# Order of a block's input projections, with the vector work of its recurrence placed inside one of them

**Profiler page.** How to read it: one execution, slowest core, us unless ns; L and a number is a source line. 1 busy time by engine, 2 the same in 40 slices (tenths; PEclk the granted TensorE clock), 3 DMA queues, 4 the chain that set the end, 5 groups by cost and what they waited for, 6 DMA issues and landing times.

```text
span 3328.8 us, 61772 instructions
## 1 busy us (share of the span) xinstructions
PE 2976.4 (89%) x24632; PEld 2815.9 (85%) x24632; DVE 2033.2 (61%) x2768; ACT 1361.2 (41%) x1917; POOL 173.0 (5%) x287
## 2 busy tenths in 40 slices
PE   2698699799998999999998999849698999999997
PEld 1698688799997888888996999848696999999996
DVE  7774777677656666665445544476556555555445
ACT  1354233333345555554434334412244444444443
POOL 0121012122100000000000000012000000000000
PEclk6798899899999999999998999979898999999999
DMA  9775277688754555554552555400152555554552
GB/s 364 279 255 157 89 231 235 213 298 279 259 183 134 189 186 185 184 190 164 188 179 89 177 164 177 123 2 4 52 177 89 181 185 185 181 189 165 182 184 88
DMA packets 407390, 585.26 MB, mean 176 GB/s; under 512 B 20384, under 2 KB 368672, under 8 KB 389856
## 3 DMA queue, kind: packets, MB, share of 16 engines
q1 hardware_dynamic: 384720, 516.22, 46.8%
q0 software_dynamic: 20480, 67.13, 5.9%
q10 hardware_dynamic: 2064, 0.13, 0.0%
HBM read 581.33 MB, written 2.10 MB: 175 GB/s over the span
## 4 chain that ended last, share of the span: by engine, by line
PE 75%; DVE 13%; DMA 6%; issue 3%; ACT 2%; DVEq 0%; POOLq 0%; ACTq 0%; POOL 0%; SPq 0%
PE bank L415 16%; PE bank L416 16%; PE bank L417 16%; PE bank L422 15%; PE bank L423 8%; DMA late_ring<-w_ada_dram 4%; PE bank L1048 3%; DVE wlo L362 3%; DVE work L1819 2%; PE bank L674 1%; DVE work L1788 1%; DMA ring<-w_ada_dram 1%; ACT whi L355 1%; DVE mats L2204 0%; DVE hraw L715 0%
## 5 line engine op out<-in xcount | busy, mean ns | idle before, releaser
L362 DVE TENSOR_TENSOR wlo<-ring,whi 128x1024 fp32r<-128x1024 f32 x908 | 1085.7, 1220 | 636.3 <-ACT whi L355 635.3
L355 ACT ACTIVATE whi<-ring 128x1024 fp32r<-128x1024 f32 x908 | 943.9, 1054 | 1132.9 <-PE bank L417 742.1
L415 PE MATMUL bank<-hx,whi 128*128 128x256 f32 (+2 forms) x2704 | 781.2, 289 | 66.0 <-DVEq L533 30.2
L416 PE MATMUL bank<-hx,whi 128*128 128x256 f32 (+2 forms) x2704 | 777.2, 287 | 0.0
L417 PE MATMUL bank<-hx,wlo 128*128 128x256 f32 (+2 forms) x2704 | 777.0, 287 | 0.0
L422 PE MATMUL bank<-hx,whi 128*128 128x512 f32 x2112 | 741.9, 395 | 7.4 <-DVE hx L721 7.4
L423 PE MATMUL bank<-hx,wlo 128*128 128x256 f32 x2112 | 592.3, 280 | 0.0
L415 PEld LDWEIGHTS bank<-hx,whi 128*128 128x128 f32 x2704 | 520.9, 193 | 70.8 <-DVEq L533 31.0
L415 PE MATMUL bank<-xs,whi 128*128 128x256 f32 (+1 forms) x1920 | 545.1, 284 | 35.8 <-DVE xs L408 35.2
L416 PE MATMUL bank<-xs,whi 128*128 128x256 f32 (+1 forms) x1920 | 545.3, 284 | 0.0
L417 PE MATMUL bank<-xs,wlo 128*128 128x256 f32 (+1 forms) x1920 | 545.1, 284 | 0.0
(11 more groups left out here) (269 smaller groups left out, 2676.8 us busy)
## 6 DMA issues: line engine op xcount, KB each, us to landing
ring<-w_in_dram SPq DMA_DIRECT2D x136, 1024.0 KB, 5.4
ring<-w_up_dram SPq DMA_DIRECT2D x88, 1024.0 KB, 5.0
ring<-w_down_dram SPq DMA_DIRECT2D x88, 1024.0 KB, 4.8
ring<-w_gate_up_dram SPq DMA_DIRECT2D x88, 1024.0 KB, 5.0
late_ring<-w_ada_dram POOLq DMA_DIRECT2D x256, 256.0 KB, 4.1
ring<-w_ada_dram SPq DMA_DIRECT2D x32, 1024.0 KB, 7.5
ring<-w_o_dram SPq DMA_DIRECT2D x16, 1024.0 KB, 5.0
ring<-w_out_dram SPq DMA_DIRECT2D x16, 1024.0 KB, 5.2
```

What stands on the lines that cost most here:

```text
L355: nc.scalar.activation(half_of(whi, u, h, n), ring[:, u % PLAN[phase][3], h * n // 2:(h + 1) * n // 2], ACT.Copy)\
L362: nc.vector.tensor_tensor(half_of(wlo, u, h, n), ring[:, u % PLAN[phase][3], h * n // 2:(h + 1) * n // 2], half_of(whi, u, h, n).bitcast(F ...
L415: nc.tensor.matmul(out_ap, a[0], b[0], start=start, stop=False, **kw)
L416: nc.tensor.matmul(out_ap, a[0], b[1], start=False, stop=False, **kw)
```

**Starting point.**

- time before: 3329.79 us
- the profiled execution's own time: 3330.51 us
- its span: 3328.8 us
- TensorE matmul busy: 2976.4 us (89%)
- VectorE busy: 2033.2 us (61%)
- ScalarE busy: 1361.2 us (41%)
- GpSimd busy: 173.0 us (5%)
- mean DMA rate: 176 GB/s

**Task.**

```python
z = n @ w_in                                   # n: (1, 272, 2048), 16 meta tokens ahead of 256
y_conv = short_conv_group(z[..., :3072], conv_w)
y_rwkv = rwkv7_group(z[..., 3072:], ...)       # r, k, v (1024 each), wd (96), ad (96), gd (256)
mix = concatenate([y_conv, y_rwkv]) @ w_out

def short_conv_group(zc, conv_w):
    gate_b, gate_c, hx = split(zc, 3)
    return gate_b * causal_dwconv(gate_c * hx, conv_w)     # width 3

def rwkv7_group(zr, ...):
    zr = token_shift(zr, mu)
    log_w = -exp(-0.5) * sigmoid(w0 + tanh(wd) @ w_decay_up)
    a = sigmoid(a0 + ad @ a_up)
    g = sigmoid(gd) @ g_up
    kk = k * k_k, in 16 heads of 64
    kk = kk / max(sqrt(sum(kk * kk over the head)), 1e-12)
    k = k * (1 + (a - 1) * k_a)
    y = rwkv7_scan(r, exp(log_w), k, v, -kk, kk * a)        # in chunks of 64 tokens in the kernel
    return (group_norm(y) * ln_w + ln_b + bonus) * g
```

**Modification.** The stream's order becomes `rkv`, `lora`, `conv2`. The four turns of `conv2` are written out, and after each of their 48 quarters every engine may do a piece of the scan's preparation (`beside_conv2(k)`). The key norm is summed per head onto 16 partitions by a selecting matrix (`pick`), its root and inverse are taken there, and a product with repeated columns of the identity spreads it back. Decay sums, centring and blends come in pieces. The weights of the two low-rank products go to ring slot 3 ahead of `conv2`'s weights; the convolution's results are built in `yconv` itself. The stages `rkv` and `lora` end without a meeting. The zeroed operands of the scan's first chunk are set after `conv2`, on VectorE and GpSimd.

```diff
-          ("conv2", 4, 6, 3, 1), ("rkv", 3, 8, 4, 1), ("lora", 1, 4, 4, 2),
+          ("rkv", 3, 8, 4, 1), ("lora", 1, 4, 4, 2), ("conv2", 4, 6, 3, 1),
...
+        squares = sb("squares", [P, KW, NT], at=xs_at)
...
+        Ep0 = sb("Ep0", [P, KW, META])[:]
...
+        per_head = yconv[0:RH, KW - 1, :]
+        blend = yconv[:, KW - 2, :]
...
+        def pick_heads(j):
+            return const("pick")[:, 14 - 2 * j:14 - 2 * j + RH]
...
-            phase("conv2", halves_of("conv2", w2, lambda s: s * W, UNIT))
...
-            sp.wait_ge(*free[2])
-            sp.dma_start(ring[0:LORA, 2, 0:W], A["w_decay_up_2"]).then_inc(lora_landed, 16)
-            sp.dma_start(ring[0:LORA, 2, W:2 * W], A["a_up_2"]).then_inc(lora_landed, 16)
             sp.wait_ge(*free[3])
+            sp.dma_start(ring[0:LORA, 3, 0:W], A["w_decay_up_2"]).then_inc(lora_landed, 16)
+            sp.dma_start(ring[0:LORA, 3, W:2 * W], A["a_up_2"]).then_inc(lora_landed, 16)
+            phase("conv2", halves_of("conv2", w2, lambda s: s * W, UNIT))
+            sp.wait_ge(loraup_tiles, 2 * KW)
             sp.dma_start(weights(3, 2, W), feature_major(A["g_up_2"])).then_inc(gate_landed, 16)
-            free[2], free[3] = (loraup_tiles, 2 * KW), (gate_tiles, KW)
+            free[3] = (gate_tiles, KW)
...
+                    if between:
+                        between(quarter)
...
-            linear("conv2", lambda s: (hx, NT, False), free=lambda i, q: pe.wait_ge((b_copied, c_copied, x_read)[q // 2], i * 2 + (q % 2 - 1)))
-            phase_end(pe, 13)
             linear("rkv", lambda s: (hx, NT, False))
-            phase_end(pe, 14)
-            linear("lora", lambda s: (hx, NT, False))
-            pe.wait_ge(lora_landed, 32)
-            pe.wait_ge(lora_ready, 2)
-            for u in range(2):
-                for j in range(KW):
-                    if u == 0:
-                        if j == 0:
-                            pe.wait_ge(evac["lora"], 4)
+            phase_end(pe, 13, meet=False)
+            for s in range(2):
+                pair_of_tiles("lora", s, 0, hx, NT, lambda q: pe.wait_ge(evac["rkv"], 2 * KW + q + 1))
+            phase_end(pe, 14, meet=False)
+            def beside_conv2(k):
+                if k == 5:
+                    pe.wait_ge(kk_squared, 1)
+                    pe.wait_ge(evac["rkv"], 3 * KW)
+                    for j in range(KW):
+                        last = nc.tensor.matmul(bank[0:RH, 6, 0:NT], pick_heads(j), squares[:, j, :], start=j == 0, stop=j == KW - 1)
+                    last.then_inc(kk_summed, 1)
+                if 7 <= k < 7 + 2 * KW:
+                    n = k - 7
+                    u, j = n // KW, n % KW
+                    if n == 0:
+                        pe.wait_ge(lora_landed, 32)
+                        pe.wait_ge(lora_ready, 1)
+                    elif n == 1:
+                        pe.wait_ge(kk_floored, 1)
                     else:
-                        pe.wait_ge(loraup_evac, j + 1)
-                    nc.tensor.matmul(bank[:, j, 0:NT], ring[0:LORA, 2, u * W + j * P:u * W + (j + 1) * P],
+                        pe.wait_ge(loraup_evac, n - 1)
+                    nc.tensor.matmul(bank[:, 6 + (n + 1) % 2, 0:NT], ring[0:LORA, 3, u * W + j * P:u * W + (j + 1) * P],
                                      wdad[0:LORA, u, :], start=True, stop=True).then_inc(loraup_tiles, 1)
-            for j in range(KW):
-                pe.wait_ge(kk_squared, 1)
-                pe.wait_ge(loraup_evac, KW + j + 1)
-                nc.tensor.matmul(bank[:, j, 0:NT], const("heads"), temp8[:, j, :], start=True, stop=True).then_inc(kk_summed, 1)
+                if 24 <= k < 24 + KW:
+                    j = k - 24
+                    if j < 2:
+                        pe.wait_ge(kk_inverse, 1)
+                        pe.wait_ge(loraup_evac, 2 * KW)
+                    else:
+                        pe.wait_ge(kk_scaled, j - 1)
+                    for e in range(2):
+                        last = nc.tensor.matmul(bank[e * RN:(e + 1) * RN, 6 + j % 2, 0:NT],
+                                                const("ident")[0:RH, 2 * j + e:2 * j + e + 1].to_broadcast([RH, RN]), per_head,
+                                                start=True, stop=True)
+                    last.then_inc(kk_spread, 1)
+            for i in range(4):
+                def conv_bank(q):
+                    if i:
+                        pe.wait_ge((b_copied, c_copied, x_read)[q // 2], i * 2 + (q % 2 - 1))
+                    elif q < 4:
+                        pe.wait_ge(evac["lora"], q + 1)
+                    else:
+                        pe.wait_ge(evac["rkv"], 2 * KW + q + 1)
+                for s in range(3):
+                    pair_of_tiles("conv2", s, i, hx, NT, conv_bank, between=lambda quarter: beside_conv2(12 * i + 4 * s + quarter))
...
-            act.wait_ge(evac["lora"], 4)
-            nc.scalar.activation(wdad[0:LORA, 0, :], wdad[0:LORA, 0, :], ACT.Tanh).then_inc(lora_ready, 2)
-            for t in range(2):
-                nc.scalar.activation(gd[:, t, :], gd[:, t, :], ACT.Sigmoid)
-            for u, (dst, shift) in enumerate(((lw, "w0"), (aa, "a0"))):
-                for j in range(KW):
-                    act.wait_ge(loraup_tiles, u * KW + j + 1)
-                    nc.scalar.activation(dst[:, j, :], bank[:, j, 0:NT], ACT.Sigmoid, bias=param(shift, j)).then_inc(loraup_evac, 1)
-            act.wait_ge(kk_floored, 1)
-            nc.scalar.activation(all8(temp8b), all8(temp8b), ACT.Sqrt).then_inc(kk_rooted, 1)
+            phase_end(act, 14, meet=False)
+            def beside_conv2(k):
+                if k == 3:
+                    act.wait_ge(evac["lora"], 4)
+                    nc.scalar.activation(wdad[0:LORA, 0, :], wdad[0:LORA, 0, :], ACT.Tanh).then_inc(lora_ready, 1)
+                if k == 4:
+                    for t in range(2):
+                        nc.scalar.activation(gd[:, t, :], gd[:, t, :], ACT.Sigmoid)
+                if k == 7:
+                    act.wait_ge(kk_floored, 1)
+                    nc.scalar.activation(per_head, per_head, ACT.Sqrt).then_inc(kk_rooted, 1)
+                if 7 <= k < 7 + 2 * KW:
+                    n = k - 7
+                    u, j = n // KW, n % KW
+                    act.wait_ge(loraup_tiles, n + 1)
+                    nc.scalar.activation((lw, aa)[u][:, j, :], bank[:, 6 + (n + 1) % 2, 0:NT], ACT.Sigmoid,
+                                         bias=param(("w0", "a0")[u], j)).then_inc(loraup_evac, 1)
+                if k == 26:
+                    act.wait_ge(cum_done, 1)
+                    nc.scalar.activation(Ep0, cums[:, :, 0:META], ACT.Exp)
+                    nc.scalar.activation(cums[:, :, 0:META], cums[:, :, 0:META], ACT.Exp, scale=-1.0)
+                    nc.scalar.activation(lw[:, :, 0:META], lw[:, :, 0:META], ACT.Exp)
+                    nc.scalar.activation(ecm, mids, ACT.Exp)
+            for k in range(48):
+                i, s, quarter = k // 12, k // 4 % 3, k % 4
+                if k < 44:
+                    round_half("conv2", (k // 2 + 2) % 6, (k // 2 + 2) // 6, k % 2)
+                beside_conv2(k)
+                if quarter == 3 and s < 2:
+                    if s == 0 and i:
+                        act.wait_ge(evac["conv2"], i * 2)
+                    multiplied(act, "conv2", 2 * s + 1, i)
+                    for t in range(2):
+                        nc.scalar.activation((bs, cs)[s][:, t, :], bank[:, 2 * s + t, 0:NT], ACT.Copy)\
+                            .then_inc((b_copied, c_copied)[s], 1)
...
-            for j in range(KW):
-                last = nc.vector.tensor_scalar(kk[:, j, :], zr[:, KW + j, :], param("k_k", j), None, ALU.mult)
-            step(last)
-            nc.vector.tensor_tensor(all8(temp8), all8(kk), all8(kk), ALU.mult).then_inc(kk_squared, 1)
-            dve.wait_ge(loraup_evac, KW)
-            nc.vector.tensor_scalar(all8(lw), all8(lw), -DECAY_SCALE, None, ALU.mult)
-            for j in range(KW):
-                dve.wait_ge(kk_summed, j + 1)
-                last = nc.vector.tensor_scalar(temp8b[:, j, :], bank[:, j, 0:NT], 1e-24, None, ALU.max)
-            last.then_inc(kk_floored, 1)
-            dve.wait_ge(kk_rooted, 1)
-            step(nc.vector.reciprocal(all8(temp8b), all8(temp8b)))
-            nc.vector.tensor_tensor(all8(kk), all8(kk), all8(temp8b), ALU.mult)
+            phase_end(dve, 14, meet=False)
+            def beside_conv2(k):
+                if k < 2:
+                    for j in range(4 * k, 4 * k + 4):
+                        last = nc.vector.tensor_scalar(kk[:, j, :], zr[:, KW + j, :], param("k_k", j), None, ALU.mult)
+                    step(last)
+                elif k < 4:
+                    half = slice(4 * (k - 2), 4 * (k - 1))
+                    last = nc.vector.tensor_tensor(all8(squares[:, half, :]), all8(kk[:, half, :]), all8(kk[:, half, :]), ALU.mult)
+                    if k == 3:
```

(153 more changed lines are left out.)

21 lines of the change are left out of this document (5 added, 16 removed).

**After the run.** Faster: a run takes 1.1% less time than it did.

With the change the kernel takes 3293.35 us, the median of 4 executions (3289.95 to 3295.47), against 3329.94 us before (4 executions, 3328.99 to 3337.11): a ratio of 0.9885, 95% interval 0.9867 to 0.9902. It is faster by 36.6 us, 1.15%.

A forecast was written before the change was run, and what follows sets the result against it. The prediction took TensorE to bound the projections and a serial chain, mostly on VectorE, the stretch before the scan. Its terms, -44.4 - 9 + 19 + 3 - 2 = -33 us, gave 3296 us, range 3283 to 3309 us.

The forecast's parts named there:

- the dropped meetings: Around rkv and lora: about 9 us given back, 7 before rkv and 2 of the 2.6 us idle in lora.
- The gap: Between the last low-rank product and the scan: the 54.4 us serial chain, mostly on VectorE, becomes about 10 us.
- VectorE's part: The preparation work on VectorE, some 35 us with the shorter reciprocal, fits into conv2's 68 us of idle VectorE time.
- The small products: Between conv2's quarters on TensorE: 8 sums, 16 low-rank and 16 spreading products at 0.48 us each add 19 us.
- The stall at conv2's first weights: At conv2's start: its first weights are issued only behind lora's last split and the low-rank weights, adding 3 us.
- The clock's gain at the scan's start: At the scan's start: the clock, granted at 0.65 in the gap, should stay high and give back about 2 us.
- The other side: In conv2: pieces delay the splits, 35 quarters each wait 1.4 us, 49 us come back, 3345 us; slower given 0.03.

**Why the prediction was right, and where its terms were off.**

The time was forecast at 3296 us with a range of 3283 to 3309; it came to 3293.35 us. The direction and the main mechanism held. One term, the dropped meetings, was 4.8 us too small because a part of it was missing; three others were off by 1 to 3 us; and the small one at the scan's start came to its number for another reason than the one given.

**The main cause.** Between the last projection product and the scan's first one, 54.7 us passed before the change and 7.4 us after it: 47.4 us in the traces, the largest change of any stretch. The proof that it is the placing: the kernel with the same stage order, the same small norm and no meetings, but all pieces of the scan's preparation behind conv2, took 3314.91 us; its gap was 50.2 us. So of the 36.6 us measured, 21.6 us (25.3 us in the traces) are the interleaving, against this serial form of the pieces. Of the rest, from 3329.94 to 3314.91 us, the traces have 10.4 us in the projections, where the meetings are gone, and 4.6 us in the gap. That the other form of the norm gave the 4.6 us is likely but not shown, as no run has it alone.

**The gap, forecast to go from 54.4 to about 10 us.** It went to 7.4 us. The convolution's last steps now run two tiles at a time and end, meeting included, 4.5 us after the last product (2152.06 to 2156.54 us), where conv2's end had kept TensorE idle for 7.05 us; zeroing and features took 2.6 us, against about 3 forecast. The term was 44.4 us and measured 47.4 us. VectorE's part that had to fit under conv2 was put at some 35 us. In the row of before it is 40.9 us up to the scan, 29 without what the reciprocal saves, and the projections took on 25.1 us of it (157.83 us of VectorE work before, 182.92 after).

**The meetings, forecast to give back 9 us.** This is the term furthest off in size. The idle time was 7.05 and 3.27 us, 10.3 us in all, and it is gone. The second was read as 2.6 us from a row that begins after the wait had begun. Left out was what the clock did behind each of these waits. In the trace of before, busy time by stretch (us, busy us of TensorE's matmuls and loads, VectorE, ScalarE and GpSimd, then the granted clock, DMA share and GB/s):

```profile
1967.80:1977.00 9.20, 9.17 (x60) 9.17 (x61) 1.43 (x2) 2.12 (x2) 0.00 (x0) 0.81 0.00 0
1977.00:2114.30 137.30, 137.28 (x1094) 137.06 (x1092) 65.17 (x68) 56.02 (x67) 0.00 (x0) 1.00 0.57 169
2117.50:2127.00 9.50, 9.45 (x63) 9.45 (x64) 1.72 (x2) 2.12 (x2) 0.00 (x0) 0.82 0.01 2
```

TensorE looks fully busy in the first and third row and does 81 and 82% of the work: 9.2 x 0.19 + 9.5 x 0.18 = 3.5 us. So the meetings had cost 13.8 us. With them put back into the changed kernel the projections took 347.37 us instead of 335.84, 11.5 us longer.

**The small products, forecast at 19 us.** They cost 17.5 us: the projections took 335.84 us with them inside and 318.34 us with them behind. Doing each twice added another 15.6 us there. That they are paid in full was right. The price of 0.48 us for each of the 40 was too high mostly for the 16 spreading ones: a pair of them lengthened conv2's step from 3.01 to 3.81 us, so 0.40 us each, where a low-rank one lengthened it to 3.47 us, 0.46 us. The check on the whole stretch: -13.8 + 17.5 + 1.9 (the waits at conv2's first weights) + 1.1 (a lower granted clock in the first 10 us, 0.73 against 0.84) = +6.7 us, against +7.1 us in the traces.

**The stall at conv2's first weights, forecast at 3 us.** It was 1.6 us, 1.9 with a wait of 0.26 us ahead of lora. With the low-rank weights issued from GpSimd, and so no longer ahead of conv2's in their queue, it was 0.26 us; the projections fell by 2.2 us, 0.9 of which are a higher clock in their first 10 us.

**The clock's gain at the scan's start, forecast at 2 us.** From the scan's first product to the end the traces differ by 2.3 us, 1.4 of them in the scan's first step (10.27 us to 8.87 us). The number is near, and that is luck, since the reason given, that the clock would stay high, did not hold: the granted clock in that step is 0.69, against 0.67 before, and it had fallen in the 7 us without matmuls. What the step lost is VectorE's work. Before the change the centring of the decay sums stood in its chain, and VectorE read the product's result (L2204) only behind it, 4.86 us after the product's start:

```profile
2197.75 2.69 DVE cums L2163 x8
...
2200.47 2.29 DVE work L2165
2202.76 1.21 DVE mats L2204 x2
```

After the change this work lies under conv2, and the same reading comes 3.72 us after the product's start, behind the product alone:

```profile
2159.15 3.69 PE bank L1089 x32
...
2162.87 1.30 DVE mats L2280 x2
```

That is 1.1 of the 1.4 us. The 0.9 us beyond this step are less than the 5.3 us by which the same stretch varies among the traces of kernels with the change.

**The other side, at 3345 us.** It was the fear that the pieces would delay the splits, 1.4 us in each of 35 quarters. They don't: TensorE was busy in 162.00 of 162.00 us of conv2. The fear has a measurable core. An added reciprocal of 13.7 us in one piece stalled TensorE by 6.27 us and cost 8.8 us of projections; cut into eight it cost 0.3 us.

**Sum.** The terms as forecast gave -33 us. The two spans differ by 41.0 us and the medians by 36.6 us. So by the traces the forecast was some 8 us short, and that 3296 us lies so near the median of 3293.35 us is in part luck. The profiled execution of the changed kernel was the fastest of its four, and the others have no trace, so where they lose their 2 to 5 us was not seen; the stretch ahead of the projections alone varied by 4.7 us across the traces of this study.

**What to carry to other kernels.**

Serial work of the lesser engines between two stages bound by TensorE belongs between the quarters of a neighbouring stage, once the stages are ordered so that its inputs come first. Count two prices. Its matmuls are paid in full there (0.40 to 0.46 us each here). And each piece should be shorter than the lead with which the operands are prepared: one of 13.7 us stalled TensorE for 6.27 us, the same work in eight of 1.85 us cost 0.3 us, with VectorE busy for 57 and 59% of the projections; how long a piece may be between these was not run. A meeting of the engines costs its idle time and then the clock behind it (7.05 and 3.27 us of idleness were each followed by some 1.7 us of slower matmuls), so look at the granted clock of the 10 us after a wait before calling those microseconds busy. When small inputs share a queue with the next stage's weights, look at what the queue waits for ahead of them: here conv2's first weights waited behind two small transfers for a ring slot, and TensorE for 1.6 us.

**What the runs showed of the hardware that was not expected.**

In the projections of these traces TensorE's granted clock fell with each wait of 2.05 us or more, and with none of 1.90 us or less. Behind 7.05 us of idleness the next 9.2 us ran at 0.81, behind 3.27 us the next 9.5 us at 0.82, behind 6.27 us the next 10 us at 0.77. At conv2's first weights the wait was 1.60 us in the changed kernel, 1.80 to 1.90 us in three kernels made from it, and the clock was 1.00 behind each; with every small product done twice the wait was 2.05 us, and the next 10 us ran at 0.83. These are mixes of the two levels, 1.2 and 2.4 GHz. The Trainium skill, in "TensorE: Matmul & The Clock Gate", Part 1, says that "the default state is throttled, and activity releases the throttle"; the trace agrees in that the clock was lower behind the longer waits and back at 1.00 after some 10 us of matmuls.

The reciprocal's time does not depend on how many partitions it uses. Over 272 columns it took 1.84 us on 16 partitions and 1.85 us on 128, four times as long as a tensor_tensor of 272 columns (0.43 us). Over 2176 columns it took 13.75 us against 2.42 us, 5.7 times as long. The gain of the per-head form is that eight tiles' sums fit into one. The Trainium skill, in "VectorE: DVE Perf Modes", section "First, the fixed hardware budget", describes the reciprocal as an iterative division with a repeat count of 8; the trace agrees that it is a slow operation, with a factor of 4 to 6 here.

A plain fp32 product over 272 columns costs about the same with two quite different shapes of weights. Doubling the 8 sums, with 128 rows and 16 columns of weights, took their run from 3.84 to 7.51 us, 0.46 us each; doubling a low-rank product, with 96 rows and 128 columns, took the step from 3.47 to 3.93 us, 0.46 us again. The spreading products are cheaper. They have 16 rows and 64 columns and come in pairs, one for each half of the partitions, and doubling a pair took the step from 3.81 to 4.27 us: 0.46 us for two. Why two of them cost as much as one of the others was not tested.
